# Full and light expert visits made jointly, in chunks of 1024 columns, and a quarter of a chunk's columns for each column group in X

## The edit

The visits H and L become three pairs, `STAGES = "PPPXL"`. In a pair the full and the light expert are worked off chunk by chunk, in chunks of 1024, 1024, 1024 and 512 columns, so that an up unit of the first three holds 1024 columns (4 KB per row) of two row blocks (in the last chunk, as before, 512 columns of four). PE's order in a chunk: the full expert's gate and up units, the light one's gate units, the turn of the full hidden values, the light up units, the full down units but one, the light turn, the last full down unit, the light down units; SP issues the units in the order full up, light up, full down, light down. The wait for `route_ready` on SP now stands behind the first 8 units. One scatter and one accumulate serve a pair; banks are dealt out anew. In a pair's last chunk ACT splits the next stage's unit 0 and makes its tokens ahead of the light turn's copy. The last light visit has the same wide chunks. In X each column group now takes a quarter of the chunk's columns over all row blocks: 16 matmuls of 128 columns a unit in place of 4 of 512, no partial sums, one transpose in place of eight matmuls, silu and product straight from PSUM on 128 columns.

```diff
+WIDTH = [1024, 1024, 1024, 512]
+UPS = {"P": [0, 12, 24, 36], "L": [0, 8, 20, 32]}
+DOWNS = {"P": [8, 20, 32, 40], "L": [16, 28, 36, 40]}
+WN = [w // 256 for w in WIDTH]
+STAGES = "PPPXL"
...
@@ SP
+            def pair_visit(p):
+                v = 2 * p
+                e = ranked_expert(sp, RANK[v]) if p else 0
+                wide_up("P", v, e, 0)
+                if p == 0:
+                    sp.wait_ge(s["route_ready"], 1)
+                le = ranked_expert(sp, RANK[v + 1])
+                for c in range(NW):
+                    if c:
+                        wide_up("P", v, e, c)
+                    wide_up("P", v + 1, le, c)
+                    wide_down("P", v, e, c)
+                    wide_down("P", v + 1, le, c)
...
@@ ACT, pair_visit, per chunk c
+                    light_gate("P", v + 1, p, c)
+                    wide_turned(v, c)
+                    for idx in range(d, d + WN[c]):
+                        upper(v, p, idx)
+                    if c == NW - 1:
+                        upper(v + 2, p + 1, 0)
+                        for hf in range(2):
+                            tokens(p + 1, hf)
+                    light_turned("P", v + 1, c)
...
@@ DVE, pair_visit
+                low_units(v, p, 0, (3, 4))
+                if p:
+                    accumulate(p - 1)
+                else:
+                    light_tokens("P", 0)
+                low_units(v, p, 0, (5, 6, 7))
+                for c in range(NW):
+                    n, d, rest = UPS["P"][c], DOWNS["P"][c], WN[c] - 1
+                    if c:
+                        low_units(v, p, n, range(2 * WN[c]))
+                    wide_hidden(v, p, c)
+                    wide_turned(v, c)
+                    low_units(v, p, d, range(rest))
+                    if c == NW - 1:
+                        for hf in range(2):
+                            scaled(p + 1, hf)
+                    light_hidden("P", v + 1, p, c)
+                    low_units(v, p, d, (rest,))
...
+                low_units(v + 2, p + 1, 0, (0,))
+                for hf in range(2):
+                    tokens(p + 1, hf)
+                light_tokens(STAGES[p + 1], p + 1)
+                gated("P", p, p, p)
+                low_units(v + 2, p + 1, 0, (1, 2))
...
             gather_first(0, 0, 0, 0)
             rank_experts()
             dve.wait_ge(s["route_ready"], 1)
+            select_light(ranked_expert(dve, RANK[1]))
...
@@ PE
                 for k in range(4):
                     kk = 4 * kh + k
-                    last = pe.matmul(PS[g * k:g * k + g, 2, :], lx[:, kk * g:(kk + 1) * g], w[:, k, :], start=(kh == 0), stop=(kh == 1))
-                last.then_inc(s["light_used"], 1)
-
-            def extra_sums(count):
...
-                for gu, part in enumerate((lg, lu)):
-                    for f in range(4):
-                        last = pe.matmul(PS[:, 5, (4 * gu + f) * g:(4 * gu + f + 1) * g], part[:, f * P:(f + 1) * P],
-                                         K[:, C_STX:C_STX + g], start=True, stop=True)
...
+                    for q in range(4):
+                        last = pe.matmul(PS[g * q:g * q + g, 2, 0:P], lx[:, kk * g:(kk + 1) * g], w[:, k, q * P:(q + 1) * P],
                                          start=(kk == 0), stop=(kk == KD - 1))
                 last.then_inc(s["light_used"], 1)
...
+            def extra_turn(count):
+
                 pe.wait_ge(s["lu_ready"], count)
+                pe.transpose(PS[:, 5, 0:P], lu[:, 0:P], ident).then_inc(s["lh_turned"], 1)
...
+            def pair_visit(p):
+
+                v, nxt = 2 * p, STAGES[p + 1]
+                pe.wait_ge(s["xg_ready"], p * 2 + 2)
+                wide_up(p, 0, (0,))
+                if p:
+                    pe.wait_ge(s["lx_ready"], p + 1)
+                    scatter(p - 1, "P")
+                else:
+                    light_gather("P", 2)
+                wide_up(p, 0, (1,))
+                pe.wait_ge(s["acc_made"], p + 1)
+                for bank in (5, 6, 7):
+                    zeroed(bank)
+                pe.wait_ge(s["lx_ready"], p + 1)
+                for c in range(NW):
+                    if c:
+                        wide_up(p, c)
+                    light_up("P", v + 1, c, 0)
+                    wide_turn(v, c)
+                    if c == NW - 1:
+                        gather(p + 3)
+                    light_up("P", v + 1, c, 1)
+                    wide_down(v, p, c, range(WN[c] - 1))
+                    light_turn("P", v + 1, c)
+                    if c == 0:
+                        turn_selects()
+                    if c == NW - 1:
+                        light_gather(nxt, p + 3)
+                    wide_down(v, p, c, (WN[c] - 1,))
+                    light_down("P", v + 1, c)
+                    if c == 0:
+                        pe.wait_ge(s["selt_copied"], p + 1)
```

More of the change, by code:

```diff
@@ L848, in late_visit @@
                 down(VISIT - 2, 0, 24)
[L850 to L853, removed]
+            for p in range(PAIRS):
+                pair_visit(p)
+            for t in range(PAIRS, NST):
+                visit(t, t + PAIRS, ranked_expert(sp, RANK[t + PAIRS]))
             with sp.Fori(0, NLATE) as j:
@@ L1100, in visit @@
+            def visit(v, h, l, kind, done):
                 upper(v, h, 3)
@@ L1125, in visit, with light_visit @@
                     upper(v, h, idx)
-                if nxt in ("H", "X"):
-                    upper(v + 1, h + 1, 0)
-                turned(h * NCH + NCH, 0)
+                turned(done + NCH, 0)
                 if kind == "X":
[L1130 to L1148, removed]
+                    extra_turned(v, NCH - 1)
+            def light_visit(v, l):
+                light_gate("L", v, l, 0)
+                for c in range(1, NW):
+                    light_turned("L", v, c - 1)
+                    light_gate("L", v, l, c)
+                light_turned("L", v, NW - 1)
             for j in range(3):
@@ L1153, in _ @@
                 tokens(0, hf)
[L1154 to L1158, removed]
+            for p in range(PAIRS):
+                pair_visit(p)
+            visit(NE - 2, PAIRS, PAIRS, "X", FCHUNKS[NE - 2])
+            light_visit(NE - 1, PAIRS + 1)
             act.wait_ge(s["route_ready"], 1)
@@ L1506, in select, with select_light @@
                     last = dve.tensor_copy(gsel[:, b:b + 1], tab[:, 2, b, bass.ds(e, 1)])
+                if kind != "P":
+                    last.then_inc(s["sel_made"], 1)
+            def select_light(e):
+                for b in range(LB):
+                    dve.tensor_scalar(LSEL[:, b, :], K[:, C_IOL:C_IOL + P], tab[:, 0, b, bass.ds(e, 1)],
+                                      tab[:, 1, b, bass.ds(e, 1)], ALU.is_equal, ALU.mult)
+                    last = dve.tensor_copy(lgsel[:, b:b + 1], tab[:, 2, b, bass.ds(e, 1)])
                 last.then_inc(s["sel_made"], 1)
@@ L1586, in visit @@
+            def visit(t, v, h, l, kind, e, done):
                 ih = h * NCH
                 low_units(v, h, 0, (3,))
-                if nxt and v:
-                    accumulate(v - 1)
-                hidden(ih + 1, U0 + 4, ih, 0)
                 if kind == "X":
-                    extra_up(l, 0)
-                turned_select(kind, v)
-                if nxt:
-                    select(nxt, e)
+                    accumulate(t - 1)
+                hidden(done + 1, U0 + 4, ih, 0)
+                if kind == "X":
+                    extra_hidden(v, l, 0)
+                turned_select(kind, t)
+                if kind == "X":
+                    select("L", e)
@@ new lines, in light_up @@
+            def light_up(kind, v, c, gu):
+                g, w, n = GROUP["L"], WIDTH[c] // 2, 8 // WN[c]
+                for j in range(WN[c]):
+                    raw_w = light_raw(kind, v, UPS[kind][c] + gu * WN[c] + j, n)
+                    for k in range(n):
+                        kk = n * j + k
+                        for q in range(2):
+                            last = pe.matmul(PS[g * q:g * q + g, LIGHT_BANKS[kind][gu], 0:w], lx[:, kk * g:(kk + 1) * g],
+                                             raw_w[:, k, q * w:(q + 1) * w], start=(kk == 0), stop=(kk == KD - 1))
+                    last.then_inc(s["light_used"], 1)
@@ L2250, in _ @@
+                light_turn("L", v, NW - 1)
+                light_down("L", v, NW - 1)
+            gather(1)
+            for p in range(PAIRS):
+                pair_visit(p)
+            visit(PAIRS, NE - 2, PAIRS, PAIRS, "X", FCHUNKS[NE - 2])
+            light_visit(NST - 1, NE - 1, PAIRS + 1)
+            scatter(NST - 1, "L")
             pe.wait_ge(s["route_ready"], 1)
```

490 lines of the change are left out of this document (273 added, 217 removed).

## The program it belongs to

```python
logits = jnp.einsum('bnd,de->bne', h, router)
top_logit, top_idx = lax.top_k(logits, 2)
gates = sum(one_hot(top_idx, 8) * softmax(top_logit)[..., None], axis=-2)
for e in range(8):
    g, u = split(h @ w_in[e], 2)          # w_in[e]: 1024 x 7168
    out = out + gates[..., e:e + 1] * ((silu(g) * u) @ w_out[e])   # w_out[e]: 3584 x 1024
```

## Baseline

| | us |
|---|---|
| median of 3 runs (lowest, highest) | 1929.07 (1926.9, 1930.39) |
| the profiled execution | 1927.53 |
| its span, first to last instruction | 1925.8 |
| mean granted TensorE clock in it | 0.965 |

### Its profile

How to read it: one execution, slowest core, us unless ns; L and a number is a source line. 1 busy time by engine, 2 the same in 40 slices (tenths; PEclk the granted TensorE clock), 3 DMA queues, 4 the chain that set the end, 5 groups by cost and what they waited for, 6 DMA issues and landing times.

```text
span 1925.8 us, 21923 instructions
## 1 busy us (share of the span) xinstructions
PE 1730.1 (90%) x8979; PEld 1213.2 (63%) x8980; DVE 797.9 (41%) x988; ACT 670.0 (35%) x755; POOL 284.0 (15%) x104
## 2 busy tenths in 40 slices
PE   5997789999999986986999879998899978999984
PEld 3675577777778875555786447763577635666641
DVE  3157342222232354336784048730578204555201
ACT  4223342122222344434672036710377003455101
POOL 0000011100101120002331013400144001222000
PEclk8998789999999998998999999999999999999998
DMA  9770224544432222033998999989999898777795
GB/s 381 264 259 1 88 66 175 197 173 170 172 141 80 96 92 84 1 121 128 324 367 316 394 394 394 377 323 394 394 394 364 329 394 325 253 242 244 266 394 206
DMA packets 194776, 470.68 MB, mean 244 GB/s; under 512 B 8457, under 2 KB 34034, under 8 KB 188018
## 3 DMA queue, kind: packets, MB, share of 16 engines
q1 hardware_dynamic: 191474, 463.29, 65.9%
q10 hardware_dynamic: 3200, 5.96, 0.9%
HBM read 468.15 MB, written 1.07 MB: 244 GB/s over the span
## 4 chain that ended last, share of the span: by engine, by line
PE 68%; DMA 7%; SPq 7%; DVE 6%; ACT 5%; POOL 3%; issue 2%; DVEq 0%; ACTq 0%
PE PS L287 14%; PE PS L289 13%; PE PS L288 13%; SPq L235 6%; PE PS L2083 5%; POOL low L268 3%; DMA raw<-in_moe_w_in_dram 3%; ACT high L259 3%; PE PS L2037 3%; PE PS L2039 3%; PE PS L2038 3%; PE PS L1700 2%; PE PS L2101 2%; DVE low L268 2%; DMA raw<-in_moe_w_out_dram 2%
## 5 line engine op out<-in xcount | busy, mean ns | idle before, releaser
L268 DVE TENSOR_TENSOR low<-raw,high 128x2048 fp32r<-128x2048 f32 (+2 forms) x172 | 348.9, 2037 | 328.9 <-ACT high L259 327.4
L259 ACT ACTIVATE high<-raw 128x2048 fp32r<-128x2048 f32 (+2 forms) x172 | 325.2, 1894 | 387.4 <-PE PS L289 268.1
L287 PE MATMUL PS<-high,ah 128*128 128x512 f32 (+2 forms) x918 | 370.7, 404 | 28.9 <-DVE al L1520 9.8
L289 PE MATMUL PS<-high,al 128*128 128x512 f32 (+2 forms) x918 | 360.1, 392 | 0.0
L288 PE MATMUL PS<-low,ah 128*128 128x512 f32 (+2 forms) x918 | 359.9, 392 | 0.0
L268 POOL TENSOR_TENSOR low<-raw,high 128x1024 fp32r<-128x1024 f32 (+2 forms) x57 | 188.0, 3299 | 1117.9 <-ACT high L259 1117.9
L287 PEld LDWEIGHTS PS<-high,ah 128*128 128x128 f32 x918 | 175.8, 192 | 101.8 <-issue 36.5
L289 PEld LDWEIGHTS PS<-high,al 128*128 128x128 f32 x918 | 175.6, 191 | 36.8
L288 PEld LDWEIGHTS PS<-low,ah 128*128 128x128 f32 x918 | 176.2, 192 | 32.5
L2083 PE MATMUL PS<-raw,work 128*64 128x256 f32 x1168 | 136.8, 383 | 21.8 <-DMA raw<-in_moe_w_in_dram 21.8
L287 PE MATMUL PS<-ah,high 128*128 128x512 f32 (+1 forms) x392 | 153.5, 392 | 2.9 <-issue 2.9
(11 more groups left out here) (320 smaller groups left out, 1891.6 us busy)
## 6 DMA issues: line engine op xcount, KB each, us to landing
raw<-in_moe_w_in_dram SPq DMA_DIRECT2D x149, 1024.0 KB, 8.9
raw<-in_moe_w_out_dram SPq DMA_DIRECT2D x76, 1024.0 KB, 9.1
raw<-in_ada_w_dram SPq DMA_DIRECT2D x48, 1024.0 KB, 7.9
ah_behind<-in_moe_w_in_dram SPq DMA_DIRECT2D x35, 1024.0 KB, 8.9
raw<-in_ffn_w_in_dram SPq DMA_DIRECT2D x22, 1024.0 KB, 5.1
X<-in_moe_w_in_dram SPq DMA_DIRECT2D x21, 1024.0 KB, 11.3
al_behind<-in_moe_w_in_dram SPq DMA_DIRECT2D x19, 1024.0 KB, 8.5
al_behind<-in_moe_w_out_dram SPq DMA_DIRECT2D x18, 1024.0 KB, 10.7
```

The costliest lines, as they stand in the source:

```text
L259: act.activation(high[n % SPL][:, 0:width], buf[:, 0:width], ACT.Copy).then_inc(high_made, 1)
L268: eng.tensor_tensor(low[n % SPL][:, c0:c1], buf[:, c0:c1], high[n % SPL][:, c0:c1].bitcast(F32), ALU.subtract).then_inc(low_made[n % SPL], 1)
L287: pe.matmul(o, sh, mh, start=start, stop=False)
L289: return pe.matmul(o, sl, mh, start=False, stop=stop)
```

## Measured

The edit saved 2.6% of the run time.

The changed kernel takes **1877.53 us** (median, 1875.18 to 1883.56); the kernel before, on the same chip, 1929.45. The ratio is 0.9738, interval 0.9713 to 0.9762. The profiled execution took 1877.39 us, its span is 1875.5. Forecast: 1877.

The account below looks back on a forecast made before the run. Full visits were taken as bound by TensorE, light ones by weights, with a ring too short to even them out. Savings of 36 (X's first turn), 11 (X) and 4 (last visit) make 51: 1927.5 - 51 = 1876.5, 1877; range 1858 to 1915.

Parts of the forecast that it names:

- The start: First pair's beginning: ninth weight unit lands at 915 us; unit 17 (counted from 0), waiting for the first light unit's slot, at 944.
- A pair's cycle: Time per pair, bound by the weights: 217 us of loads plus 6 of stall, 223; TensorE's work 212.
- the stall: Gap in weight loads at a pair's end, until the first light unit's slot comes free: 6 us (0 to 12).
- T: Landing of a pair's last weight unit but one: 1112 us in the first pair, 1558 in the third.
- X's first turn: First turn of hidden values in stage X: T + 39 = 1597 us, before at 1633.2, so 36 us sooner.
- X: Stage X from first turn to end, bound by TensorE: 170.5 us before, 7 x 1.6 = 11 us saved.
- The last visit: Final light visit, bound by the weights: 24 up units land 0.14 us sooner each, 3.4 us, taken as 4.
- the first rival: Pairs held back by handoffs: slots come free later, a pair costs as before; 1913 us or in part between; chance 0.20.
- wide rows gain nothing: 4 KB rows cut as columns from 28 KB rows load no faster than before: 1897 us; chance 0.08.
- records bind: In X TensorE takes records in at its own pace; at 60 ns a chunk is 26.9 us: 1895; chance 0.10.
- slower: X's short records do not run side by side: 3.4 us against 1.00, 28 times, 1944 us; chance 0.07.
- the prediction's 27.8 us: X's chunk if each record cost 62 ns of sequencer time, against 24.3 expected; sum 24 us higher.

## Review

### Why the prediction was right, step by step

- **The start.** Unit 17 was to land at 944: 945.1. The ninth unit, at 915: 916.1.
- **A pair's cycle**, 223 = 217 of weights and 6 of stall (the stall's own terms, 49 + 5.1 - 48.8, make 5.3). Landing to landing: 221.3 and 222.0. The median spacing is 2.56 us a unit (2.57); behind the first pair's end three long gaps exceed it by 5.2 us together. TensorE's work was put at 212 and is 213.1 and 214.5. That the weights bind by a few us is shown from both sides, by half the light loads (215) and by TensorE's added work (+1 for 6).
- **T**, 1112 and 1558: 1113.7 and 1557.0. **X's first turn**, 1597: 1597.8. From T to this turn it took 40.8 us, where 39 were summed; with `accumulate` moved, and no dip of the clock in the pair's end, it was 39.2.
- **X**, 159.3 from its first turn, a chunk 24.3, an extra unit 1.0: 159.3, 24.2 and 1.05. That the 159.3 is met to the tenth is luck: the first chunk took 26.3 us here without a dip of the clock, and 27.8 to 29.2 in the seven other executions with the same form of X.
- **The last visit**, 4 us saved: 2.7. The rows were priced at 3.4 of it; with 2 KB rows again the visit lost only 1.2. The tail, not priced, gave 1.0, so the sum of 51 stands against 50.3.

Two steps inside were mis-sized, both in the stall. The DVE waits on the way to the first light unit were put at some 4 us and are 1.9, so this unit came at T + 45.4, not T + 47, and the load into its slot landed at T + 52.4, not T + 54.1: 3.6 us behind the weights' pace of T + 48.8 and not 5.3. The load behind it, which the text did not count, came 3.85 us later and lost 1.3 more. These two errors had opposite signs, and the stall came out near 6 by that luck. The text also counted only what TensorE would wait for the splits queued behind `accumulate`, not that they delay a slot, by 7.6 us at one issue of SP; as far as the landings show, that delay was made up for before it could count.

The sign for the first rival, that TensorE waits for splits inside the pairs, was badly chosen: it does, 16 us in two pairs, and the rival is false all the same: with half the light loads 12 of the 16 us went, so those splits were late by their weights. The rate (over 385 GB/s) was the better sign.

Of the rivals, *wide rows gain nothing* fell by 14.4 us, *records bind* and *slower* by the 1.05 us unit. The Trainium skill, "TensorE: Matmul & The Clock Gate", section "Wait — 56ns, not 53.3ns?", also puts the distance between starts of matmuls at no less than about 25 ns; here 64 matmuls of four column groups took 1.10 us, 17 ns from start to start, with their 64 loads beside them, so by the measurement that floor does not hold over groups side by side. The price of 62 ns from the same section is one per matmul, while the prediction's 27.8 us gave it to the weight loads too; for the 32 matmuls of an extra unit alone it makes 2.0 us, an estimate, and the unit took 1.05, so that this price was not paid here. Another reading there was off without harm: the 0.24 us for a record of 512 columns is of fp32r records, and by the fp32 row of the gather (0.106 us for 128 columns) it is 0.42, which only strengthens the case for groups side by side.

### What to carry to other kernels

Two stages of which one is bound by TensorE and the other by weights can take less when they run interleaved, if the ring is too short to even them out: here 27 us over three pairs. The test for what binds afterwards is to lighten one side and load the other, not to read who waits for whom. Before pricing an instruction that waits on another engine, list the slots that the work behind it frees, since the transfers issued into them are late too; then look which of the late slots comes last. Here 7.6 us at one issue were made up for, and 1.6 us of TensorE's on the way to a later slot were not. Four column groups side by side took records of 64 columns without a loss, so the partial sums, which kept the records at 512, could go.

### What the runs showed of the hardware that was not expected

- With 32-column weights in four column groups, loads and matmuls of fp32 go in at 16 ns (128 columns; 32 and 32 in 1.05 us), 8.6 ns (64 columns) and 5.1 ns (32 columns) a record; only the last costs time, 1.30 us against 1.05 a unit.
- Whole pairs ran at 397 to 398 GB/s with their wide units in rows of 4 KB and, in the same order, at 389 to 390 with these units in rows of 2 KB; DMA shows as busy in both (1.01 to 1.02 and 1.04).
- In ten of the eleven profiled executions the granted clock is lower in X's first chunk (means of 0.88 or 0.94), in the changed kernel's it is lower only before it, at the third pair's end (0.89), where some of the others fall too. Two profiled spans can thus differ by 1 to 3 us at one place without any effect of the edit between them.
